# Two expert slots weighted together on ScalarE: one gelu, then two gates, then two diagonals

## The chip, the cores and the metric

The kernel runs on one core of one Trainium2 chip, in float32. The metric is the device time of one execution in microseconds, as the median of several runs. TensorE (PE) does the matmuls, VectorE (DVE), ScalarE (ACT) and GpSimd (POOL) the rest, and SyncE (SP) issues most plain DMAs; 16 DMA engines move the data.

## The reference

One inference step of a two-layer decoder for 512 prompt tokens and 8 sample tokens, width 1024. Layer 0 has a convolution and a gated linear attention, layer 1 a latent attention with a paged cache. After each of them comes an expert layer (PEER), which every token goes through:

```
def peer(h, w_q, sub_keys, u_tab, v_tab):
    q = (xf @ w_q).reshape(n, H_P, 2, D_HALF)                 # H_P = 8 heads
    s = jnp.einsum('nhcd,hckd->nhck', q, sub_keys)
    s_top, i_top = lax.top_k(s, TOPK)                         # TOPK = 16
    ...
    ids = i1 * N_KEYS + i2                                    # 16 experts of 16384
    gates = jax.nn.softmax(c_top, axis=-1)
    ...
        act = jax.nn.gelu(jnp.einsum('td,thkd->thk', xb, u_tab[ib]), approximate=False) * gb
        return jnp.einsum('thk,thkd->td', act, v_tab[ib])
```

So for each token, head and chosen expert a row u and a row v of 1024 numbers are fetched; the dot of the token with u goes through gelu, is multiplied by the gate, and weights v in the sum.

## The kernel before

The expert layers are `peer_layer` (from line 966), called once for each layer. The table holds u and v of an expert side by side, 2048 numbers or 8192 bytes. A **slot** is one expert for 128 tokens: one indirect DMA by POOL (line 1177, helper `gather`) brings 128 rows into one of `RING = 8` buffers of `rows`. There are 64 rounds of 16 slots (4 tiles of 128 prompt tokens x 8 heads, in each of the two layers) and 8 slots in each layer for the sample tokens, 1040 slots in all.

A slot then goes through four engines:

- VectorE (`dot`, line 1569) waits for the rows (`rows_in`) and makes the dot of u with the token, 128 numbers, into a column of `dots`; it signals `dotted`.
- ScalarE (`weigh`, lines 1291 to 1303) makes gelu of that column into `acts` (line 1297), times the gate into `gated` (line 1299), and scales a 64-wide unit matrix by it into `diag` (line 1303); each of the three waits for the one before through a semaphore (`gelud`, `gated_ready`), and the last signals `diag_ready`.
- TensorE (`experts`, line 1788) multiplies `diag` with v and adds it up in `acc`, 8 matmuls of 64x64 by 64x512 a slot; it signals `rows_used`. Sample slots have 8 narrower matmuls (line 1780).
- POOL waits in `gather` for `rows_used` of the slot 8 back and issues the next gather into the buffer that came free.

The order on each engine is written out by hand in loops over the rounds `n` and, within a round, over 8 groups `g` of `GROUP = 2` slots; a group is also called a pair here. The four small buffers `dots`, `acts`, `gated` and `diag` have four places, one for a pair. Between the pairs other work is hooked in: on TensorE the queries of a head two rounds ahead (`queries`, line 1720, 32 matmuls ahead of the first pair of a round, for 16 heads of a layer), their scores (line 1730), and in each group one step of the latent attention, which is computed alongside (`latent_round`, `sample_round`). On VectorE it is the top-16 routing, on ScalarE copies out of PSUM (`q_out`, `s_out`), an `exp` after the seventh pair of a round (line 1289), and steps of the attention. When ScalarE goes from another table function back to gelu, a table load of 1.28 us stands before line 1297. Near the end of layer 1 the queries of the sample tokens are made in 16 groups, each with a small matmul block (lines 1745 and 1755) and a copy on ScalarE (1269, 1278) ahead of the next pair. At the end of a layer `add_to_x` (line 1587) adds `acc` to x.

Of the kernel before, what the change touches and what calls it, by code (L numbers as in the profile page):

```python
# [18 lines left out]
ACT = mybir.ActivationFunctionType  # L19
# [934 lines left out]
GROUP = 2  # L954
# [11 lines left out]
def peer_layer(nc, w, layer, ident, x_sb, smp, out):  # L966
# [11 lines left out]
    with ExitStack() as ctx:  # L978
        def sb(name, shape, dt=F32):
            return ctx.enter_context(nc.sbuf_tensor(f"p{layer}_{name}", shape, dt))  # L980
# [48 lines left out]
        dots = sb("dots", [128, 4, GROUP])  # L1029
        acts = sb("acts", [128, 4, GROUP])  # L1030
        gated = sb("gated", [128, 4, GROUP])
# [18 lines left out]
        dotted, gelud, gated_ready, diag_ready, rows_used, acc_used = (sem(n) for n in ("dotted", "gelud", "gated_ready", "diag_ready", "rows_used", "acc_used"))  # L1050
# [22 lines left out]
        def first_slot(n):  # L1073
            return TOPK * n + (H_P if n >= SMP_AT else 0)
# [128 lines left out]
        def _(act):  # L1203
# [87 lines left out]
            def weigh(slot, gate, unit=unit64, n=64):  # L1291

                i = slot // GROUP
                for j in range(GROUP):
                    k = slot + j
                    act.wait_ge(dotted, k + 1)
                    nc.scalar.activation(acts[:, i % 4, j:j + 1], dots[:, i % 4, j:j + 1], ACT.Gelu).then_inc(gelud, 1)  # L1297
                    act.wait_ge(gelud, k + 1)
                    nc.scalar.mul(gated[:, i % 4, j:j + 1], acts[:, i % 4, j:j + 1], gate[:, j:j + 1]).then_inc(gated_ready, 1)  # L1299
                    act.wait_ge(gated_ready, k + 1)  # L1300
                    if i >= 4:
                        act.wait_ge(rows_used, k - 4 * GROUP + 1)
                    nc.scalar.mul(diag[:, i % 4, j, 0:n], unit[:], gated[:, i % 4, j:j + 1]).then_inc(diag_ready, 1)  # L1303
# [19 lines left out]
            def gelu(i):  # L1323
                n, k = divmod(GROUP * i - (H_P if GROUP * i >= SMP_SLOT else 0), TOPK)
                weigh(GROUP * i, gates[:, n % (AHEAD + 1), k:k + GROUP])

            def sample_slots():
                act.wait_ge(smp_step, 6)
                for g in range(H_P // GROUP):
                    weigh(SMP_SLOT + GROUP * g, smp_gates[:, GROUP * g:GROUP * g + GROUP], own_row, DEC_BATCH)  # L1330
                    if last_layer and g == 1:
                        end_square(3)
                        end_roots(slice(3, 4), 4)
# [24 lines left out]
            for n in range(NW):  # L1358
                m = n + AHEAD
                i = first_slot(n) // GROUP  # L1360
# [1710 lines left out]
```

## Time and profile before

| what | value |
|---|---|
| three runs, median (lowest to highest) | 3280.95 us (3280.48 to 3285.12) |
| profiled execution, its own time | 3285.56 us |
| span of that profile | 3282.7 us |
| busy: PE, DVE, ACT, POOL | 2449.5, 2181.5, 1564.4, 1238.6 us |
| moved by DMA | 1240.70 MB, of it 1128.34 MB in the queue of the gathers |
| mean granted clock of TensorE | 0.843 of full |

The span is what the profiler recorded from the first instruction to the last; the execution's own time is 2.9 us longer. Busy times are sums over instructions. The chain of waits in this profile names mostly the gathers (18% of the span), then the expert matmuls (6%) and the query matmuls (3%).

### The profile page before, as it was taken

The page shows a single profiled execution, that of the slowest core. Times are in us where ns is not written, and L with a number is a line of the kernel's source. Part 1 is how long each engine was busy: PE and PEld are TensorE (multiplying, and loading weights), DVE is VectorE, ACT ScalarE, POOL GpSimd, SP SyncE. Part 2 cuts the span into 40 slices and gives each one's busy share as a digit, 9 for nine tenths or more (in the row PEclk, how much of TensorE's full clock was granted, in tenths as well). Part 3 has the DMA queues.
Part 4 walks back from the last instruction along what each step waited for, and adds up shares of the span by engine and source line. Part 5 has one row for each costly group of instructions (what it writes and reads, how often), then busy time and mean ns, then how long its engine had stood idle before and what let it go on. Part 6 is the DMA issues. An engine that isn't in the chain of part 4 may idle for free. (4 is left out here: it accounts for less than half of the span.)

```text
span 3282.7 us, 44408 instructions
## 1 busy us (share of the span) xinstructions
PE 2449.5 (75%) x15335; PEld 1102.2 (34%) x15335; DVE 2181.5 (66%) x5413; ACT 1564.4 (48%) x4416; POOL 1238.6 (38%) x1114
## 2 busy tenths in 40 slices
PE   8988777656678787677775788887767878676565
PEld 7644422111124443242223244432434434222121
DVE  4873566776677677765765566887666666676566
ACT  3112344434455566533553355666355565564345
POOL 0110333444444344433441343444344444443342
PEclk9979877766689899887887799999889989987587
DMA  4022899999999999999997899999999999999998
GB/s 173 1 86 87 356 426 425 427 426 427 427 420 391 421 419 410 423 389 406 426 426 298 363 408 421 422 421 422 372 426 426 426 425 426 426 426 424 425 411 356
DMA packets 215854, 1240.70 MB, mean 378 GB/s; under 512 B 28015, under 2 KB 63503, under 8 KB 72773
## 3 DMA queue, kind: packets, MB, share of 16 engines
q0 software_dynamic: 154368, 1128.34, 82.1%
q1 hardware_dynamic: 59965, 108.63, 8.8%
q8 instruction: 121, 1.98, 0.2%
q10 hardware_dynamic: 1296, 0.90, 0.1%
q14 instruction: 104, 0.85, 0.1%
HBM read 1233.79 MB, written 4.46 MB: 377 GB/s over the span
## 5 line engine op out<-in xcount | busy, mean ns | idle before, releaser
L1788 PE MATMUL p_acc<-p_rows,p_diag 64*64 64x512 f32 x8192 | 1295.0, 737 | 660.1 <-ACT p_diag L1303 609.3
L1177 POOL DMA_INDIRECT p_rows<-in_peer_uv,p_ids x1024 | 1150.7, 1124 | 1674.2 <-PE p_acc L1788 1504.5
L1569 DVE CUSTOM_DVE_ANT_0 p_rows<-p_rows,p_x_n 128x1024 f32<-128x1024 f32 x1040 | 1258.0, 1223 | 703.9 <-DMA p_rows<-in_peer_uv,p_ids 670.7
L1297 ACT ACTIVATE p_acts<-p_dots 128x1 f32<-128x1 f32 x1040 | 210.3, 202 | 1143.3 <-DVE p_dots L1569 1106.9
L1788 PEld LDWEIGHTS p_acc<-p_rows,p_diag 64*64 64x64 f32 x8192 | 275.2, 152 | 1414.2 <-ACT p_diag L1303 1167.2
L1303 ACT ACTIVATE p_diag<-p_unit,p_gated 128x64 f32<-128x64 f32 x1024 | 357.5, 349 | 33.3
L1299 ACT ACTIVATE p_gated<-p_acts,p_gates 128x1 f32<-128x1 f32 x1024 | 302.9, 296 | 33.4
L1720 PE MATMUL p_q_banks<-p_xT,p_w_q 128*128 128x256 f32 (+3 forms) x1152 | 247.2, 377 | 21.6 <-DMA p_keys<-in_keysT 13.2
L1720 PEld LDWEIGHTS p_q_banks<-p_xT,p_w_q 128*128 128x128 f32 x1152 | 211.8, 206 | 59.1 <-issue 32.1
L1297 ACT ACT_TABLE_LOAD x132 | 169.4, 1283 | 5.7 <-DVE p_dots L1569 3.4
L2812 PE MATMUL r_bank<-ident,r_arena 128*128 128x128 f32 x512 | 76.8, 294 | 15.4 <-ACT s_share L2603 7.7
L541 DVE SCALAR_TENSOR_TENSOR a_conv<-a_u,a_conv_wc,a_conv 128x512 f32<-128x512 f32 x120 | 86.6, 795 | 0.0
L1569 DVE DVE_READ_ACCUMULATOR2_ANT p_dots<- 128x1 f32 x1040 | 85.8, 82 | 0.0
L688 PE MATMUL a_ps<-a_xT,a_w_in 128*128 128x260 f32 x384 | 85.7, 384 | 0.1
L2812 PEld LDWEIGHTS r_bank<-ident,r_arena 128*128 128x128 f32 x512 | 60.8, 150 | 66.5 <-issue 40.7
L1289 ACT ACT_TABLE_LOAD x64 | 82.1, 1283 | 1.1
L688 PEld LDWEIGHTS a_ps<-a_xT,a_w_in 128*128 128x128 f32 x384 | 72.5, 190 | 11.9 <-issue 0.4
L2363 PE MATMUL r_bank<-r_arena 128*128 128x256 f32 x192 | 56.4, 458 | 18.1 <-DMA r_arena<-in_c_w_out 18.1
L1241 ACT COPY p_qT<-p_q_banks 128x512 f32<-128x512 f32 (+1 forms) x36 | 19.2, 533 | 83.5 <-PE p_q_banks L1720 75.5
L727 PE MATMUL a_ps<-a_w_in,a_xT 128*128 128x512 f32 x128 | 56.5, 597 | 0.9 <-DVE a_u L528 0.9
L265 POOL TENSOR_TENSOR a_r<-a_r,a_head_gain 128x512 f32<-128x512 f32 x4 | 13.7, 3429 | 114.2 <-ACT a_r L339 114.2
L2363 PEld LDWEIGHTS r_bank<-r_arena 128*128 128x128 f32 x192 | 43.8, 234 | 38.2 <-DMA r_arena<-in_c_w_out 20.7
(417 smaller groups left out, 2707.4 us busy)
## 6 DMA issues: line engine op xcount, KB each, us to landing
p_w_q<-in_w_q_heads SPq DMA_DIRECT2D x35, 1024.0 KB
p_rows<-in_peer_uv,p_ids POOLq DMA_INDIRECT x1024
r_arena<-in_c_w_out SPq DMA_DIRECT2D x8, 1024.0 KB, 45.9
a_w_in<-in_ab_w_in SPq DMA_DIRECT2D x6, 1024.0 KB, 11.5
r_arena<-in_w_qx SPq DMA_DIRECT2D x16, 384.0 KB
r_arena<-in_c_w_in SPq DMA_DIRECT2D x2, 2688.0 KB, 13.4
r_arena<-in_w_q_heads SPq DMA_DIRECT2D x5, 1024.0 KB
p_keys<-in_keysT SPq DMA_DIRECT2D x35, 128.0 KB
```

The source lines that it names most:

```text
L541: ins = nc.vector.scalar_tensor_tensor(out=conv[:, c, 0:SEQ], in0=u[:, c, i:i + SEQ], scalar=conv_wc[:, c, i:i + 1], in1=conv[:, c, 0:SEQ] ...
L688: last = nc.tensor.matmul(ps[bank][:, 512 * b:512 * b + half], w_in[:, k, at:at + 128], xT[:, k, half_of(b)], start=(k == 0), stop=(k == K ...
L1177: nc.gpsimd.indirect_dma_start(out=rows[:, slot % RING, :], out_offset=None, in_=w[f"peer_uv{layer}"], in_offset=bass.IndirectOffsetOnAxis ...
L1289: nc.scalar.activation(ex[:], rel[:], ACT.Exp, accum_out=ex_sum[:]).then_inc(ex_ready, 1)
L1297: nc.scalar.activation(acts[:, i % 4, j:j + 1], dots[:, i % 4, j:j + 1], ACT.Gelu).then_inc(gelud, 1)
L1299: nc.scalar.mul(gated[:, i % 4, j:j + 1], acts[:, i % 4, j:j + 1], gate[:, j:j + 1]).then_inc(gated_ready, 1)
L1303: nc.scalar.mul(diag[:, i % 4, j, 0:n], unit[:], gated[:, i % 4, j:j + 1]).then_inc(diag_ready, 1)
L1569: nc.vector.tensor_tensor_reduce(rows[:, k % RING, 0:D_MODEL], rows[:, k % RING, 0:D_MODEL], x, 1.0, 0.0, ALU.mult, ALU.add, dots[:, slot ...
L1720: last = nc.tensor.matmul(q_banks[:, c, lo:hi], w_q[:, i % HEADS_IN, k, 128 * c:128 * c + 128], xT[:, k, lo:hi], start=(k == 0), stop=(k = ...
L1788: last = nc.tensor.matmul(acc[64 * c:64 * c + 64, 512 * r:512 * r + 512], diag[of, slot // GROUP % 4, j, :], rows[of, (slot + j) % RING, a ...
L2363: last = nc.tensor.matmul(banks[2 * (q % 2) + i][:, 0:256], oT[:, k, 128 * i:128 * i + 128], w_out[:, W_SLOTS - 1 - q, k, :], start=(k == ...
L2812: last = nc.tensor.transpose(bank[:, 256 * c + 128 * u:256 * c + 128 * u + 128], past[:, p % PAGES, at:at + 128], ident[:])
```

## The change

In `weigh` the loop over the two slots of a pair is split. One gelu over both columns waits until both dots are there. Then both gates are multiplied in without a wait between them, and then the two diagonals are made, each after its own gate. The semaphore `gelud` counts pairs instead of slots; `dotted`, `gated_ready` and `diag_ready` still count slots, and no other engine's code changes.

```diff
             def weigh(slot, gate, unit=unit64, n=64):
 
                 i = slot // GROUP
+                act.wait_ge(dotted, slot + GROUP)
+                nc.scalar.activation(acts[:, i % 4, :], dots[:, i % 4, :], ACT.Gelu).then_inc(gelud, 1)
+                act.wait_ge(gelud, i + 1)
+                for j in range(GROUP):
+                    nc.scalar.mul(gated[:, i % 4, j:j + 1], acts[:, i % 4, j:j + 1], gate[:, j:j + 1]).then_inc(gated_ready, 1)
                 for j in range(GROUP):
                     k = slot + j
-                    act.wait_ge(dotted, k + 1)
-                    nc.scalar.activation(acts[:, i % 4, j:j + 1], dots[:, i % 4, j:j + 1], ACT.Gelu).then_inc(gelud, 1)
-                    act.wait_ge(gelud, k + 1)
-                    nc.scalar.mul(gated[:, i % 4, j:j + 1], acts[:, i % 4, j:j + 1], gate[:, j:j + 1]).then_inc(gated_ready, 1)
                     act.wait_ge(gated_ready, k + 1)
                     if i >= 4:
                         act.wait_ge(rows_used, k - 4 * GROUP + 1)
                     nc.scalar.mul(diag[:, i % 4, j, 0:n], unit[:], gated[:, i % 4, j:j + 1]).then_inc(diag_ready, 1)
```

## Rows read from the trace of the kernel before

**Rows 1.** The page's head: the span, and busy time, share and instructions by engine.

```profile
span 3282.7 us, 44408 instructions
PE 2449.5 (75%) x15335; PEld 1102.2 (34%) x15335; DVE 2181.5 (66%) x5413; ACT 1564.4 (48%) x4416; POOL 1238.6 (38%) x1114
```

**Rows 2.** Groups by line: out<-in, count | busy us, mean ns | idle before, releaser.

```profile
L1788 PE MATMUL p_acc<-p_rows,p_diag 64*64 64x512 f32 x8192 | 1295.0, 737 | 660.1 <-ACT p_diag L1303 609.3
L1177 POOL DMA_INDIRECT p_rows<-in_peer_uv,p_ids x1024 | 1150.7, 1124 | 1674.2 <-PE p_acc L1788 1504.5
L1569 DVE CUSTOM_DVE_ANT_0 p_rows<-p_rows,p_x_n 128x1024 f32<-128x1024 f32 x1040 | 1258.0, 1223 | 703.9 <-DMA p_rows<-in_peer_uv,p_ids 670.7
L1297 ACT ACTIVATE p_acts<-p_dots 128x1 f32<-128x1 f32 x1040 | 210.3, 202 | 1143.3 <-DVE p_dots L1569 1106.9
...
L1720 PE MATMUL p_q_banks<-p_xT,p_w_q 128*128 128x256 f32 (+3 forms) x1152 | 247.2, 377 | 21.6 <-DMA p_keys<-in_keysT 13.2
...
L1297 ACT ACT_TABLE_LOAD x132 | 169.4, 1283 | 5.7 <-DVE p_dots L1569 3.4
```

**Rows 3.** Stretches: length, busy us (count) by engine, granted clock, DMA share, GB/s.

```profile
400.00:990.00 590.00, 397.49 (x2152) 113.96 (x2152) 409.47 (x1032) 259.70 (x806) 253.67 (x232) 0.74 1.01 426
990.00:1002.00 12.00, 11.48 (x72) 7.71 (x69) 6.73 (x12) 7.27 (x16) 3.41 (x4) 1.00 0.76 292
...
1450.00:1465.00 15.00, 12.02 (x56) 8.32 (x60) 4.24 (x13) 1.70 (x6) 2.02 (x2) 0.76 0.69 268
...
1740.00:1830.00 90.00, 55.41 (x316) 38.09 (x320) 42.55 (x138) 26.45 (x73) 18.56 (x23) 0.77 0.67 256
...
2345.00:2365.00 20.00, 12.56 (x52) 8.69 (x56) 6.19 (x24) 2.56 (x10) 3.54 (x4) 0.74 0.68 268
2365.00:3240.00 875.00, 627.14 (x4802) 258.64 (x4794) 577.72 (x1494) 467.72 (x1318) 372.19 (x329) 0.84 1.01 423
...
3124.00:3220.00 96.00, 63.50 (x484) 22.56 (x480) 52.75 (x113) 39.42 (x144) 39.65 (x38) 0.85 0.99 413
```

**Rows 4.** Time line of ACT (start us, us, instruction): two slots in a burst.

```profile
984.68 0.20 ACT L1297 ACTIVATE p_acts<-p_dots 128x1 f32<-128x1 f32 x1
984.92 0.30 ACT L1299 ACTIVATE p_gated<-p_acts,p_gates 128x1 f32<-128x1 f32 x1
985.25 0.35 ACT L1303 ACTIVATE p_diag<-p_unit,p_gated 128x64 f32<-128x64 f32 x1
985.50 0.19 ACT L1297 ACTIVATE p_acts<-p_dots 128x1 f32<-128x1 f32 x1
```

**Rows 5.** Time line: the last two slots of layer 0 and what follows.

```profile
1743.77 1.99 PE L1788 MATMUL p_acc<-p_rows,p_diag 64*64 64x512 f32 x8
...
1745.22 0.20 ACT L1297 ACTIVATE p_acts<-p_dots 128x1 f32<-128x1 f32 x1 [1.51 <-DVE p_dots L1569]
...
1746.18 1.69 PE L1788 MATMUL p_acc<-p_rows,p_diag 64*64 64x512 f32 x8 [0.43 <-ACT p_diag L1303]
...
1747.96 1.38 DVE L1587 TENSOR_TENSOR x_sb<-x_sb,p_acc 64x512 f32<-64x512 f32 x2
```

**Rows 6.** Time line of PE around a block of query matmuls.

```profile
985.65 3.69 PE L1788 MATMUL p_acc<-p_rows,p_diag 64*64 64x512 f32 x16 [5.20 <-ACT p_diag L1303]
...
990.17 7.07 PE L1720 MATMUL p_q_banks<-p_xT,p_w_q 128*128 128x256 f32 x32
997.17 3.66 PE L1788 MATMUL p_acc<-p_rows,p_diag 64*64 64x512 f32 x32
```

**Rows 7.** Time line of POOL: the first gather after that block.

```profile
998.56 0.94 POOL L1177 DMA_INDIRECT p_rows<-in_peer_uv,p_ids  x1 [7.98 <-PE p_acc L1788]
```

**Rows 8.** Time line of PE in the sample's query steps: one of 16 groups.

```profile
3184.56 1.95 PE L1788 MATMUL p_acc<-p_rows,p_diag 64*64 64x512 f32 x16 [1.32 <-ACT p_diag L1303]
```

**Rows 9.** Time line of PE: the last slot of the kernel.

```profile
3270.74 1.04 PE L1780 MATMUL p_acc<-p_rows,p_diag 128*8 128x256 f32 x8 [1.40 <-ACT p_diag L1303]
```

## The prediction

> **What bounds the kernel now.** I read the page's groups by line first, then the share of the DMA engines in stretches, and last the time line of each place where that share falls. In the groups no engine is full: TensorE (PE) is busy 75% of the span, VectorE (DVE) 66%, ScalarE (ACT) 48% [rows 1]. ACT's gelu stands idle 1143 us before its 1040 activations, and GpSimd (POOL) sits 1674 us before its 1024 gathers, nearly all of it waiting for the expert matmuls to give a ring buffer back [rows 2]. That looks like a chain over four engines, in which a later release would cost time. The stretches say otherwise. From 400 to 990 us the 16 DMA engines are busy 1.01 of the time at 426 GB/s, and from 2365 to 3240 us again 1.01 [rows 3]. The bound is the transport of the gathered expert rows. One slot brings 128 rows of 8192 bytes, 1.05 MB, which at 426 GB/s takes 2.46 us; eight of them, the ring, are 19.7 us. POOL waits because the ring is full, not because it is late.
>
> The DMA engines run dry only where PE is held up by another task: 990 to 1002 us, share 0.76, so 0.24 x 12 = 2.9 us; 1450 to 1465 us, 0.31 x 15 = 4.7 us; 2345 to 2365 us, 0.32 x 20 = 6.4 us; and around the turn from layer 0 to layer 1, 0.33 x 90 = 30 us [rows 3]. The first of these shows how: a block of 32 query matmuls lies 7.07 us on PE between two pairs of slots, the pairs' diagonals wait ready (32 matmuls, four slots, follow without a break, 3.66 us), and POOL's next gather starts at 998.56 after 7.98 us of waiting [rows 6, 7]. So a microsecond that the change adds costs time in three kinds of place: where DMA is dry, where its queue is nearly so, and at the two layer ends, where no later slot covers it.
>
> **Part 1: one gelu less per pair.** 1040 slots are 520 pairs, so 520 activations at 0.202 us go, 105 us of ACT's busy time [rows 2]. ACT is idle for half of the span [rows 1]; nothing of this is on the path. The second column adds one element per partition. The table loads before gelu stay: each stands where another function came before, always at the first slot of a pair as the helper orders it, and the change leaves these places alone. Most have no idle time before them (5.7 us over 132 [rows 2]), so they run ahead of the wait for the dot and stay under it.
>
> **Part 2: the wait for both dots.** Where rows arrive at DMA pace the second dot comes about 2.46 us after the first, and ACT stands idle before its gelu (1.51 us at 1745.22 [rows 5]); where VectorE is late and takes both together it comes about 1.2 us after. The first slot's diagonal is later by that. What is queued behind this wait on ACT was already behind the second slot of the pair, so it gains no new wait.
>
> **Part 3: the order gate, gate, diagonal, diagonal.** Before, a slot's gelu, gate and diagonal start at 984.68, 984.92 and 985.25, and the next gelu at 985.50 [rows 4]: diagonal 0.57 us after gelu, and the next instruction 0.25 us after a diagonal that is 0.35 us long, an overlap of 0.10. No row shows a gate directly behind a gate. With the same overlap it would start 0.30 - 0.10 = 0.20 us after the first, and the first diagonal 0.20 after that, by when the first gate's result is there. Its start is then 0.24 + 0.20 + 0.20 = 0.64 us after gelu, 0.07 more than before. The bounds: 0.57 (no cost, if the second gate hides in the first one's latency) and 0.87 (both at full length, 0.24 + 0.30 + 0.33). I take 0.64, since every row with work ready behind it shows the overlap. The second diagonal comes 0.25 later, at 0.89: in a burst 0.50 earlier than before (0.82 + 0.57 = 1.39), at DMA pace 0.32 later.
>
> The Trainium skill, "ScalarE: Activation LUTs", What ACT_TABLE_LOAD costs, says that back-to-back activations overlap by about 93 ns; the 0.10 above agrees for a diagonal with a gelu behind it, and no run yet shows it for two gates. By it the step is 0.06 us, without any overlap 0.30.
>
> **Part 4: PE does both slots in one go.** At DMA pace PE took slot k while k+1 was on its way. Now it takes both after the second dot, so k+1 waits for 0.07 us and then for the eight matmuls of slot k: 0.86 us at the full clock (3.66 us for four slots, 0.9 each [rows 6]), or 3.69 - 1.99 = 1.70 us at half clock (16 matmuls against 8 [rows 5, 6]). Ring buffers are therefore free 1.2 to 2.5 us later for the first slot of a pair and 0.9 to 1.8 us later for the second.
>
> **What of this is on the path.** In the saturated stretches nothing: of 19.7 us of ring, a row needs after its landing some 1.2 us dot, 1 us ACT, 1.1 to 2 us matmuls and 1 us gather issue, about 5 us, and 2.5 us more still leaves about 12 us of queued transfers, except behind query blocks.
> - *Behind query blocks and the other dry places.* The pair ahead of the block stands behind ACT's table loads, so both dots are done and only Part 3's 0.07 us counts; the slots after it wait for PE, not for ACT. Three places, 0.2 us. Bounds: -1 us (the second diagonal 0.50 us earlier in the two places where ACT ends the wait), +4 us.
> - *The sample's query steps, inside 3124 to 3220 us.* Here each of 16 groups is a chain on its own: experts on PE (16 matmuls, 1.95 us, after 1.32 us of idling for the diagonal [rows 8]), a small query block, a copy and the next gelu on ACT. The dots are long done. 16 x 0.07 = 1.1 us; DMA has a share of 0.99 there [rows 3] and holds back part of the chain, so I count half, 0.6 us. Bounds 0 and 16 x 0.30 = 4.8 us.
> - *End of layer 0.* The last slot's matmuls start 1746.18 and take 1.69 us, and the sums onto x follow at once at 1747.96 [rows 5]. With the pair in one go: 0.07 + 1.70 = 1.8 us, less about 0.1 for the clock that was rising there: 1.7 us. Bounds 0.3 (16 matmuls at full clock, 1.95 us) and 2.1.
> - *End of the kernel.* The same with narrow matmuls, 1.04 us for a slot [rows 9]: 0.07 + 0.86 = 0.9 us. Bounds 0.4 and 1.1.
>
> Sum: 0.2 + 0.6 + 1.7 + 0.9 = +3.4 us. The profiled execution took 3285.56 us, so 3289.0 on its scale. It lies 4.6 us above the median of the three runs, 3280.95, so the forecast for a median is 3284.4 us. A difference of less than 0.2%, 6.6 us, can't be told from no change in this kernel.
>
> **Rivals.**
> - *The ring runs dry behind the query blocks (slower).* There are 1152 / 32 = 36 blocks [rows 2], 32 of them among running slots. Each uses up the queue that was there; at 998.56 the wait has passed the point, DMA is dry. If at ten others less than about 1 us is left, the later release of Parts 2 and 4 (0.9 to 2.5 us) opens a gap of about 0.9 us at each: 9 + 3.4 = +12 us, 3293. For it: only 0.24 of 12 us was lost at the place shown, so its neighbours must be near the edge. Against: just ahead of a block the pairs are in a burst, where the delay is 0.07 us. It decides from the point where the delay exceeds what is left in the queue.
> - *PE's clock falls (slower).* It is at 0.74 of full from 400 to 990 us, where PE waits between single slots, and 1.00 at 990 to 1002, where it has work without a break [rows 3]. Fewer but longer idle times could send more query blocks to 1.2 GHz. A block is 7.07 us at the full clock; if half of its matmuls ran at half clock it would take some 3.5 us more, and at three or four blocks with little queue left that is +12 us beside the sum: 3296. The opposite is as open: 16 matmuls in one go may hold the clock up. The Trainium skill, "TensorE: Matmul & The Clock Gate", HAM oscillation, says that short work between waits lets the array fall back to half rate; it speaks against this change if the idle time counts and for it if the length of the burst does.
> - *ACT's bursts get shorter (faster).* Where ACT is late after table loads, the second diagonal and all that follows come 0.50 us earlier. If that chain is what empties the DMA queue, the dry time in mid-layer shrinks. That is 2.9 + 4.7 + 6.4 = 14 us in all; more can't be won there. If the half goes and some of the layer turn too: -8 us, 3273. Against: at each such place the row after shows PE as the late one, with four slots waiting.
>
> **Chances.** Forecast (+1 to +10 us, nearly all hidden) 0.61, of which 0.54 stay within 0.2%; ring dry 0.15; clock 0.09; ACT bursts 0.13; a faster or slower result by something else 0.02. So faster 0.13, same 0.56, slower 0.31. The forecast's own range is 3279 to 3290; with the rivals 3275 to 3297.
>
> **What would show it.** Gelu at line 1297 half as often at about the same length; two gates 0.20 us apart, the first diagonal 0.64 us after gelu; POOL's idle time unchanged in sum, while its gathers come in pairs; DMA share 1.01 in the long stretches as before, and the dry stretches no longer than 1 us more each; slot matmuls always 16 in a row. The turn from layer 0 later by 1.7 us against its last landing. I am wrong if new dry stretches appear behind query blocks, if the clock in 400 to 990 us leaves 0.74 by more than 0.05, or if the diagonals come 0.87 us after gelu and the stretch of the sample's query steps grows by 4 us.

## The result, and the profile after

Over 15 runs of each, the changed kernel takes 3291.39 us in the median (3284.25 to 3294.53), the kernel before 3281.76 us (3279.25 to 3285.27). The ratio is 1.0028, 95% interval 1.0020 to 1.0035: 9.6 us slower, where +3.4 us was forecast. That is inside the stated range and beyond the 0.2% below which I had put more than half of the chance.

The profiled execution of the changed kernel took 3290.41 us, 4.9 us more than the one of before; so of the 9.6 us a comparison of the two traces can show about half. First the page's head and its groups by line, which answer to [rows 1, 2]:

```profile
span 3288.4 us, 43888 instructions
PE 2373.8 (72%) x15335; PEld 1116.0 (34%) x15335; DVE 2180.1 (66%) x5413; ACT 1300.6 (40%) x3896; POOL 1278.6 (39%) x1114
...
L1177 POOL DMA_INDIRECT p_rows<-in_peer_uv,p_ids x1024 | 1191.4, 1163 | 1647.9 <-PE p_acc L1789 1449.4
L1789 PE MATMUL p_acc<-p_rows,p_diag 64*64 64x512 f32 x8192 | 1242.8, 733 | 764.1 <-ACT p_diag L1304 754.8
...
L1295 ACT ACTIVATE p_acts<-p_dots 128x2 f32<-128x2 f32 x520 | 105.8, 203 | 1434.9 <-DVE p_dots L1570 1433.7
...
L1295 ACT ACT_TABLE_LOAD x132 | 169.4, 1283 | 10.6 <-DVE p_dots L1570 8.3
```

Gelu is issued half as often at the same 0.20 us, ACT is busy 264 us less, and nothing of it is won: its wait for dots before gelu has grown from 1143 to 1435 us. The instruction order of the other engines is the old one. Now the stretches of [rows 3] in the changed kernel (length, busy us by engine, granted clock, DMA share, GB/s):

```profile
400.00:990.00 590.00, 364.53 (x2151) 123.05 (x2153) 408.28 (x1031) 198.13 (x688) 258.52 (x230) 0.81 1.01 423
990.00:1002.00 12.00, 12.00 (x70) 8.01 (x66) 6.08 (x11) 5.00 (x17) 2.39 (x3) 0.88 0.91 376
...
1450.00:1465.00 15.00, 7.86 (x35) 5.30 (x36) 4.16 (x16) 1.16 (x5) 2.10 (x3) 0.77 0.71 286
...
2345.00:2365.00 20.00, 10.51 (x49) 6.64 (x42) 6.10 (x20) 1.18 (x6) 3.28 (x5) 0.74 0.61 245
2365.00:3240.00 875.00, 607.68 (x4787) 263.07 (x4789) 572.83 (x1485) 388.26 (x1162) 393.49 (x327) 0.86 1.01 421
3124.00:3220.00 96.00, 62.92 (x468) 22.37 (x472) 55.89 (x121) 32.50 (x124) 40.43 (x36) 0.83 0.99 407
```

The DMA share is 1.01 as before in the two long stretches, but they move 423 instead of 426 and 421 instead of 423 GB/s. A loss of 3 in 426 over 590 us is 4 us. The share, which the prediction read as "saturated", doesn't see it. A difference of 3 GB/s in one stretch proves nothing alone: from 2900 to 3180 us the same two traces read 421 before and 424 after.

One block of query matmuls shows the mechanism at its plainest; in size it is not typical. On PE, the kernel before (start us, us, instruction, idle before):

```profile
475.63 2.29 PE L1788 MATMUL p_acc<-p_rows,p_diag 64*64 64x512 f32 x16 [1.36 <-ACT p_diag L1303]
477.86 7.39 PE L1720 MATMUL p_q_banks<-p_xT,p_w_q 128*128 128x264 f32 x32
```

and the changed kernel at the same block:

```profile
478.37 3.69 PE L1789 MATMUL p_acc<-p_rows,p_diag 64*64 64x512 f32 x16 [3.48 <-ACT p_diag L1304]
481.99 8.46 PE L1721 MATMUL p_q_banks<-p_xT,p_w_q 128*128 128x264 f32 x32
490.39 3.66 PE L1789 MATMUL p_acc<-p_rows,p_diag 64*64 64x512 f32 x32
```

The block waits in PE's order behind the pair ahead of it, and that pair is now late: it starts 2.7 us later, the block 4.1 us later, and the block ends at 490.4 instead of 485.2. Of these 5.2 us, 1.4 are the pair's matmuls, now without a break and at half clock (3.69 against 2.29 us) and 1.1 the block itself (8.46 against 7.39 us); the rest is the start of the pair. ACT's time line of the kernel before, with that pair:

```profile
473.31 1.28 ACT L1297 ACT_TABLE_LOAD   x1
474.67 0.20 ACT L1297 ACTIVATE p_acts<-p_dots 128x1 f32<-128x1 f32 x1
...
475.87 0.20 ACT L1297 ACTIVATE p_acts<-p_dots 128x1 f32<-128x1 f32 x1 [0.29 <-DVE p_dots L1569]
```

and of the changed kernel:

```profile
474.77 1.28 ACT L1295 ACT_TABLE_LOAD   x1
477.36 0.20 ACT L1295 ACTIVATE p_acts<-p_dots 128x2 f32<-128x2 f32 x1 [1.31 <-DVE p_dots L1570]
477.60 0.48 ACT L1298 ACTIVATE p_gated<-p_acts,p_gates 128x1 f32<-128x1 f32 x2
477.99 0.57 ACT L1304 ACTIVATE p_diag<-p_unit,p_gated 128x64 f32<-128x64 f32 x2
```

The load begins 1.46 us later, because pair 7 was late as well. It is over at 476.05, but the second dot isn't there, so ACT waits another 1.31 us. Before, the first slot had its gelu right behind the load and the second followed 1.2 us later. (The two gates take 0.48 us together, so they do start about 0.19 us apart.) Of the 26 pairs that have a query block directly behind them, ACT waits like this, 0.68 to 2.19 us, ahead of 21 in the changed kernel; ahead of the other five both dots were done.

POOL's next gather, before and after:

```profile
486.56 1.78 POOL L1177 DMA_INDIRECT p_rows<-in_peer_uv,p_ids  x1 [6.78 <-PE p_acc L1788]
```

```profile
491.78 0.94 POOL L1177 DMA_INDIRECT p_rows<-in_peer_uv,p_ids  x1 [8.48 <-PE p_acc L1789]
```

And what the DMA engines do around it. Before:

```profile
480.00:500.00 20.00, 15.86 (x104) 7.80 (x106) 10.97 (x27) 7.92 (x29) 8.94 (x8) 0.95 1.01 426
400.00:480.00 80.00, 55.05 (x323) 19.48 (x323) 52.32 (x133) 33.58 (x108) 35.03 (x32) 0.79 1.01 426
```

After:

```profile
480.00:500.00 20.00, 19.71 (x120) 10.59 (x112) 11.21 (x26) 6.00 (x25) 8.19 (x9) 0.89 0.97 387
400.00:480.00 80.00, 51.79 (x317) 20.70 (x319) 51.30 (x132) 25.63 (x93) 34.80 (x30) 0.83 1.01 418
```

From 480 to 500 us the rate falls from 426 to 387 GB/s, 39/426 x 20 = 1.8 us of transport, while the share only goes from 1.01 to 0.97; from 400 to 480 it is 8/426 x 80 = 1.5 us at an unchanged share of 1.01. How much is lost at one block differs from trace to trace: `wait_only` below, slower by as much, moves 419 GB/s from 400 to 480 us and 425 from 480 to 500. Behind which blocks the time goes is therefore read further down from all slots, and not from this one.

The two ends came as worked out. The last slots of layer 0, VectorE's read of the last dot and PE, in the changed kernel, to be set beside [rows 5]:

```profile
1746.25 0.08 DVE L1570 DVE_READ_ACCUMULATOR2_ANT p_dots<- 128x1 f32 x1
...
1747.38 3.50 PE L1789 MATMUL p_acc<-p_rows,p_diag 64*64 64x512 f32 x16 [1.78 <-ACT p_diag L1304]
```

The matmuls end 1750.88 - 1746.33 = 4.55 us after the dot. Before, gelu started at 1745.22, 0.04 after its dot, and the matmuls ended at 1747.87: 2.69 us. So +1.9 us, forecast 1.7. At the end of the kernel the last pair, first gelu in the kernel before, to be set beside [rows 9], then the changed kernel:

```profile
3269.82 0.20 ACT L1297 ACTIVATE p_acts<-p_dots 128x1 f32<-128x1 f32 x1 [1.57 <-DVE p_dots L1569]
```

```profile
3274.60 0.20 ACT L1295 ACTIVATE p_acts<-p_dots 128x2 f32<-128x2 f32 x1 [1.27 <-DVE p_dots L1570]
...
3275.56 1.90 PE L1781 MATMUL p_acc<-p_rows,p_diag 128*8 128x256 f32 x16 [0.48 <-ACT p_diag L1304]
```

The matmuls end 2.86 us after gelu's start, against 3270.74 + 1.04 - 3269.82 = 1.96 before: +0.9 us, as forecast.

### The profile page after: what moved, and what is told of

Its sections match the earlier page's. It is cut to its first block and busy times, and to the rows that moved or that the text cites. A ratio compares the mean times of both kernels' runs of the same rounds, so it can differ in the third digit from the quotient of the medians.

```text
span 3288.4 us, 43888 instructions
## 1 busy us (share of the span) xinstructions
PE 2373.8 (72%) x15335; PEld 1116.0 (34%) x15335; DVE 2180.1 (66%) x5413; ACT 1300.6 (40%) x3896; POOL 1278.6 (39%) x1114
## 5 line engine op out<-in xcount | busy, mean ns | idle before, releaser
L1177 POOL DMA_INDIRECT p_rows<-in_peer_uv,p_ids x1024 | 1191.4, 1163 | 1647.9 <-PE p_acc L1789 1449.4
L1789 PE MATMUL p_acc<-p_rows,p_diag 64*64 64x512 f32 x8192 | 1242.8, 733 | 764.1 <-ACT p_diag L1304 754.8
L1789 PEld LDWEIGHTS p_acc<-p_rows,p_diag 64*64 64x64 f32 x8192 | 304.4, 153 | 1425.5 <-ACT p_diag L1304 1079.9
L1295 ACT ACTIVATE p_acts<-p_dots 128x2 f32<-128x2 f32 x520 | 105.8, 203 | 1434.9 <-DVE p_dots L1570 1433.7
L1304 ACT ACTIVATE p_diag<-p_unit,p_gated 128x64 f32<-128x64 f32 x1024 | 292.3, 332 | 0.0
L1721 PE MATMUL p_q_banks<-p_xT,p_w_q 128*128 128x256 f32 (+3 forms) x1152 | 244.9, 374 | 23.4 <-DMA p_keys<-in_keysT 15.0
L1298 ACT ACTIVATE p_gated<-p_acts,p_gates 128x1 f32<-128x1 f32 x1024 | 245.6, 287 | 16.8
L1295 ACT ACT_TABLE_LOAD x132 | 169.4, 1283 | 10.6 <-DVE p_dots L1570 8.3
```

What stands on the lines that cost most here:

```text
L1177: nc.gpsimd.indirect_dma_start(out=rows[:, slot % RING, :], out_offset=None, in_=w[f"peer_uv{layer}"], in_offset=bass.IndirectOffsetOnAxis ...
L1295: nc.scalar.activation(acts[:, i % 4, :], dots[:, i % 4, :], ACT.Gelu).then_inc(gelud, 1)
L1721: last = nc.tensor.matmul(q_banks[:, c, lo:hi], w_q[:, i % HEADS_IN, k, 128 * c:128 * c + 128], xT[:, k, lo:hi], start=(k == 0), stop=(k = ...
L1789: last = nc.tensor.matmul(acc[64 * c:64 * c + 64, 512 * r:512 * r + 512], diag[of, slot // GROUP % 4, j, :], rows[of, (slot + j) % RING, a ...
```

## The experiments

Each ran beside the kernel before on the same chip, and its ratio is to that kernel before; 0.001 is 3.3 us. Three chips were used, one for `wait_only` and the first three mixed kernels, one for `pairs78_old`, `pairs78_new` and the two `split` kernels, one for the rest.

### Is it the wait or the new order?

`wait_only` adds one line to the kernel before and keeps its order:

```diff
                 i = slot // GROUP
+                act.wait_ge(dotted, slot + GROUP)
                 for j in range(GROUP):
                     k = slot + j
-                    act.wait_ge(dotted, k + 1)
```

> Keeps the old order (gelu, gate, diagonal, slot by slot, two gelus) and adds only the wait for both dots ahead of the pair. Theory R (the gather ring): the rows are held longer because of the wait, so the queue of gathers runs shallow behind query blocks; then this alone costs as much as the change or a little more, +9 to +14 us, since the second diagonal of a pair comes at 1.39 us after the wait instead of 0.89. Theory L (the forecast: only the layer ends and small terms): +3 to +4 us. Theory O (the new order of gates and diagonals costs the time, not the wait): within 2 us of the kernel before.

Measured: 3287.96 us beside 3279.69, ratio 1.0034 (1.0022 to 1.0046). The wait alone costs what the change costs; theory O falls. One gelu for two slots and gates ahead of diagonals are worth nothing that can be measured either way, although they take 216 us off ACT's busy time (1516.2 us in this kernel, 1300.6 in the changed one).

### Is it the ends of the layers, or the pairs ahead of the query blocks?

Three kernels that mix both orders in `weigh`, by the place of the pair. The diff is that of `ends_old`, where all pairs but a layer's last are taken together; in `g67_old` `joint` holds for the first six pairs of a round of eight, in `g67_new` for the last two:

```diff
+                joint = slot + GROUP != TOPK * NW + H_P
+                if joint:
+                    act.wait_ge(dotted, slot + GROUP)
+                    nc.scalar.activation(acts[:, i % 4, :], dots[:, i % 4, :], ACT.Gelu).then_inc(gelud, GROUP)
...
+                    if not joint:
+                        act.wait_ge(dotted, k + 1)
+                        nc.scalar.activation(acts[:, i % 4, j:j + 1], dots[:, i % 4, j:j + 1], ACT.Gelu).then_inc(gelud, 1)
```

> The changed kernel, with the last pair of each expert layer weighted slot by slot as before. Theory L: the two ends carry 2.6 of the loss, so 2.6 us less than the changed kernel's +9.6, and if the rest of the forecast were right +1. Theory R: the ends matter little, +7 to +9 us.

> The changed kernel, with the last two pairs of each round (the ones ahead of a query block, pairs 7 and 8 of 8) slot by slot as before; pairs 1 to 6 together. Theory R, as the trace after suggests it (the block starts only when the pair ahead is done, so a late pair delays the block and all behind it): most of the loss goes, +2 to +4 us. If the loss comes from ring buffers held longer everywhere: three quarters of it stay, +7 us.

> The opposite: only the last two pairs of each round together, the first six slot by slot as before. Theory R with the block delayed by the pair ahead: most of the loss is here, +6 to +8 us. If buffers held longer everywhere are the cause: a quarter, +2 to +3 us.

Measured: `ends_old` 3306.52 us, ratio 1.0077 (1.0065 to 1.0090); `g67_old` 3283.11, 1.0014 (1.0005 to 1.0023); `g67_new` 3307.50, 1.0081 (1.0069 to 1.0093). Two of the three are 25 us or more slower than before, although `ends_old` weights all pairs but one in each layer in the order of the changed kernel. No theory had that. Its table loads before gelu (group by line, ACT):

```profile
L1297 ACT ACT_TABLE_LOAD x132 | 169.4, 1283 | 226.0 <-DVE p_dots L1577 225.7
```

They stand idle 226 us waiting for the dots, against 10.6 us in the changed kernel. The other difference is the increment: `then_inc(gelud, GROUP)`, 2 instead of 1. With it the wait for the dots comes ahead of the table load, and the load's 1.28 us are no longer under the wait but behind it. So these three measure two things at once. They were made again with an increment of 1 and a count of gelus kept in the program:

```diff
-                    nc.scalar.activation(acts[:, i % 4, :], dots[:, i % 4, :], ACT.Gelu).then_inc(gelud, GROUP)
-                    act.wait_ge(gelud, slot + GROUP)
+                    nc.scalar.activation(acts[:, i % 4, :], dots[:, i % 4, :], ACT.Gelu).then_inc(gelud, 1)
+                    gelus[0] += 1
+                    act.wait_ge(gelud, gelus[0])
```

`ends_old2` (all pairs together except the last one of a layer):

> The changed kernel with the last pair of each layer slot by slot, and gelu's signal with an increment of 1, so that the table loads run ahead of the wait again (in ends_old they stood behind it, and it took +25 us). Theory L: +7 (the 2.6 us of the two ends go). Theory R or C: +7 to +9. Theory T (the table load): 15 us or more below ends_old.

Measured: 3288.86 us beside 3279.00, ratio 1.0027 (1.0017 to 1.0037), 17.7 us less than `ends_old`. The row of the loads is again

```profile
L1299 ACT ACT_TABLE_LOAD x132 | 169.4, 1283 | 10.9 <-DVE p_dots L1581 8.7
```

So theory T holds: the increment was worth 17.7 of the 27 us, and what is left is the loss of the change. The forecast's claim that the two ends carry most of the loss falls: with both ends as before it is the same as the whole change's 1.0028. Whether the ends' 1.9 and 0.9 us are in the time can't be told; theory L's +7 and theory R's +7 to +9 both lie inside the interval, +5.6 to +12.1 us.

`pairs78_old` (the last two pairs of each round slot by slot, the other six together), `pairs78_new` (its opposite) and `pair8_new` (only the last pair of each round together). The four pairs of sample slots count as pairs 1 to 4. So only the last pair of layer 0 is an eighth pair; the last one of the kernel is not, although the expectation for `pair8_new` counts both.

> As g67_old (last two pairs of each round slot by slot, pairs 1 to 6 together), but gelu signals with an increment of 1 in both orders, so that the table load runs ahead of the wait again. g67_old, whose 54 loads ahead of a joint gelu stood behind the wait, cost +4.6. Theory R with the block delayed by the pair ahead: 0 to +3 us. Buffers held longer everywhere: +7 us.

> The opposite, with an increment of 1: only the last two pairs of each round together. In g67_new (+26 us) the table loads of these pairs stood behind the wait. Theory R with the block delayed by the pair ahead: +6 to +9 us. Held longer everywhere: +2 to +3 us. Theory T (the table load behind the wait made the +26): the part above +9 goes; if it stays above +20, something else than the load is wrong with the mixed kernels.

> Only the last pair of each round together, all others slot by slot. That pair decides when the next query block starts. If the block's start is what costs: most of the +5 us of pairs78_new, +3 to +5 us. If it is the buffers that both pairs hold: half of it, +2 to +3 us. The forecast's 0.07 us at each block: within 2 us of the kernel before (with the two layer ends, which are such pairs, 2.6).

| kernel | pairs of a round taken together | ratio to before (95%) | us |
|---|---|---|---|
| changed kernel | all 8 | 1.0028 (1.0020 to 1.0035) | +9 |
| `pairs78_old` | 1 to 6 | 1.0005 (0.9996 to 1.0014) | +2 |
| `pairs78_new` | 7 and 8 | 1.0015 (1.0006 to 1.0024) | +5 |
| `pair8_new` | 8 | 1.0030 (1.0020 to 1.0040) | +10 |

Six of eight pairs together cost nothing measurable; the eighth alone costs as much as all. That pair 8 without pair 7 costs more than both was not expected by any theory; the two intervals touch between 1.0020 and 1.0024, and I leave it open whether pair 7 helps (its second diagonal comes earlier, and `exp` and two table loads stand between it and pair 8) or the two results only lie apart by chance.

An eighth pair differs from the others in two ways: table loads stand before its gelu, and a query block may stand behind its matmuls on PE. Only 26 of the 64 rounds end ahead of a block, though: the blocks stand ahead of rounds 0 to 5 and 14 to 21 of each layer, and round 0 has no pair ahead of it. The table loads for `exp` come in rounds without a block too. The traces tell the two apart. For each slot, take the start of VectorE's dot in both traces; the difference is how late the kernel runs at that slot. This table shows by how many us it grows from the first slot of each stretch to the first of the next, against the kernel before (sums before rounding):

| rounds | blocks | changed | `wait_only` | `pair8_new` | `pairs78_new` | `pairs78_old` |
|---|---|---|---|---|---|---|
| layer 0, 0 to 5 | yes | 3.2 | 2.2 | 4.4 | 2.4 | 0.0 |
| layer 0, 6 to 13 | no | -0.8 | -0.7 | -0.8 | -1.1 | 0.2 |
| layer 0, 14 to 21 | yes | 1.4 | 2.4 | 2.2 | 5.2 | -0.2 |
| layer 0, 22 to end | no | -2.7 | -1.3 | -0.7 | -0.6 | -2.1 |
| turn to layer 1 | - | -2.0 | -2.8 | -0.5 | -3.1 | -2.7 |
| layer 1, 0 to 5 | yes | 2.4 | 2.7 | 4.2 | 3.5 | 0.1 |
| layer 1, 6 to 13 | no | 2.7 | -1.1 | -2.0 | -1.9 | -0.5 |
| layer 1, 14 to 21 | yes | 0.2 | 0.5 | 1.4 | -0.2 | -0.5 |
| layer 1, 22 to end | no | 0.3 | 1.4 | 0.2 | 3.1 | 0.6 |
| with blocks, sum | | 7.2 | 7.7 | 12.2 | 10.9 | -0.6 |
| all others, sum | | -2.5 | -4.5 | -3.8 | -3.7 | -4.5 |

These are single traces, and places that an edit doesn't touch differ by 2 or 3 us (the turn in `pairs78_old`). But all four kernels that make the eighth pair wait lose 7 to 12 us in the rounds with blocks and nothing in sum elsewhere, and the one that doesn't loses nothing there. So the place is the eighth pair ahead of a query block, with what belongs to the block (the scores and copies of its head), which these runs don't tell apart. The three stretches with the clear losses are those of layer 0 and the first of layer 1; from round 14 of layer 1 on, the blocks cost little.

### Is it the reserve in the ring of row buffers?

`before_r7` and `after_r7` change one size in either kernel:

```diff
-RING = 8
+RING = 7
```

> The kernel before with a ring of 7 row buffers instead of 8. Sets the scale for the next one: 2.46 us less of queued transfers. Theory R: the shallow places get shallower, +15 to +50 us. If no place is short of buffers: within 3 us.

> The changed kernel with a ring of 7. Theory R: with less reserve the later release costs more, difference to before_r7 +15 to +40 us. Theory C (the loss comes through chains in which PE's own order is late: layer ends, the loads of the output weights, the sample's query steps, without the ring): the difference stays +8 to +11 us.

Measured: `before_r7` 3320.47 us, ratio 1.0119 (1.0104 to 1.0135); `after_r7` 3346.90 us, 1.0200 (1.0186 to 1.0214). Their difference is 26.4 us, 2.7 times that of the change with eight buffers. Theory R had 15 to 40, theory C 8 to 11. The stretches show where it builds up (`before_r7`):

```profile
340.00:700.00 360.00, 249.16 (x1310) 86.53 (x1308) 232.43 (x595) 145.81 (x466) 143.94 (x128) 0.73 0.97 398
700.00:990.00 290.00, 196.56 (x1042) 48.37 (x1042) 201.17 (x494) 127.78 (x392) 130.47 (x117) 0.72 1.01 422
...
1002.00:1450.00 448.00, 358.71 (x2066) 169.00 (x2065) 312.86 (x851) 246.59 (x705) 181.07 (x159) 0.89 0.99 403
...
2385.00:2900.00 515.00, 398.25 (x3082) 190.68 (x3082) 339.74 (x888) 293.53 (x799) 221.93 (x196) 0.87 0.99 412
2900.00:3180.00 280.00, 183.21 (x1296) 54.28 (x1296) 180.28 (x464) 131.43 (x377) 116.25 (x99) 0.74 1.01 425
```

and the same in `after_r7`:

```profile
340.00:700.00 360.00, 237.11 (x1300) 91.11 (x1300) 228.39 (x589) 111.43 (x396) 140.97 (x127) 0.80 0.95 392
700.00:990.00 290.00, 171.53 (x1010) 50.63 (x1010) 199.64 (x486) 96.32 (x333) 130.35 (x116) 0.78 1.01 421
...
1002.00:1450.00 448.00, 351.77 (x2038) 170.91 (x2037) 307.90 (x837) 203.95 (x617) 178.81 (x156) 0.88 0.97 397
...
2385.00:2900.00 515.00, 379.94 (x2989) 188.64 (x2988) 331.36 (x876) 238.92 (x684) 222.75 (x191) 0.89 0.99 407
2900.00:3180.00 280.00, 175.23 (x1342) 61.50 (x1346) 180.93 (x470) 112.01 (x337) 113.17 (x98) 0.78 1.01 425
```

From 340 to 700, 1002 to 1450 and 2385 to 2900 us, where query blocks run, the change takes 6, 6 and 5 GB/s away (5.4, 6.7 and 6.3 us of transport). From 2900 to 3180 us, without such blocks, it takes nothing, and from 700 to 990, with one or two of them, 1 GB/s, though pairs are taken together there as well. Equal times are not equal work, though, once one kernel is behind the other. By slots, as in the table above, `after_r7` falls behind `before_r7` by 19.6 us in the rounds with blocks (6.5, 6.8, 3.2 and 3.1) and by 4.4 us in all others, of which 4.7 in rounds 6 to 13 of layer 1. So with a smaller reserve the later release costs more, and mostly at the blocks; what costs time in rounds 6 to 13 of layer 1, here and in the changed kernel, these runs don't show.

### Does a shorter stall give the time back?

`split_before` and `split_after` cut the query block of either kernel in two, 16 matmuls ahead of the first pair of a round and 16 behind it (`queries` gets the halves it is to do; its own change is left out here):

```diff
                 if head is not None:
-                    queries(head, "both")
+                    queries(head, "both", (0,))
                 for g in range(GROUPS):
                     experts(...)
+                    if g == 0 and head is not None:
+                        queries(head, "both", (1,))
```

> The kernel before, with each block of 32 query matmuls cut in two: 16 ahead of the first pair of the round, 16 behind it. The stall behind which the gather queue runs shallow is half as long (3.5 us instead of 7). Theory R: faster than before by what the shallow places cost there, -2 to -8 us. Theory L: within 2 us of the kernel before.

> The changed kernel with the same cut. Theory R: with twice the reserve at each block the change costs less: difference to split_before +2 to +6 instead of +9.6. Theory L and every theory in which the loss is not at the blocks: the difference stays +9 to +10.

Measured: `split_before` 3268.24 us beside 3281.04, ratio 0.9965 (0.9951 to 0.9978), faster than both kernels; `split_after` 3277.69 us, 0.9992 (0.9983 to 1.0001). That the cut gains 12.8 us says that the blocks' stall costs time in the kernel before already. But the difference between the two is 9.4 us, as large as without the cut, and there theory R was wrong: it expected 2 to 6. The runs of the two don't overlap (3267.0 to 3270.7 and 3275.3 to 3281.0 us). The place is still the same: by slots `split_after` falls behind `split_before` by 9.8 us in the rounds with blocks, 7.2 of them in rounds 14 to 21 of layer 0, and by 2.6 us elsewhere. That fits a half block which still waits behind the late pair. In the single traces of these two the stretch from 340 to 700 us no longer loses anything (`split_before`, then `split_after`):

```profile
340.00:700.00 360.00, 249.79 (x1374) 86.75 (x1376) 239.64 (x607) 150.37 (x484) 149.91 (x135) 0.75 0.99 416
```

```profile
340.00:700.00 360.00, 235.26 (x1365) 89.03 (x1367) 240.03 (x608) 115.51 (x416) 154.19 (x134) 0.79 1.00 418
```

while later stretches lose more. One place outside the blocks is seen in the uncut kernels too, where PE waits for a load of the output weights; that load is issued by SP after a step of PE, and its transfer shares the DMA engines. Before:

```profile
2352.44 6.67 PE L2363 MATMUL r_bank<-r_arena 128*128 128x256 f32 x16 [8.10 <-DMA r_arena<-in_c_w_out]
```

and after, where the same row waits longer and an earlier one of the same stretch has begun to wait:

```profile
2334.91 3.72 PE L2364 MATMUL r_bank<-r_arena 128*128 128x256 f32 x16 [0.93 <-DMA r_arena<-in_c_w_out]
...
2355.53 6.67 PE L2364 MATMUL r_bank<-r_arena 128*128 128x256 f32 x16 [9.49 <-DMA r_arena<-in_c_w_out]
```

1.39 + 0.93 = 2.3 us more, in a chain from PE to SP to DMA to PE that doesn't run through the ring. It lies in rounds 6 to 13 of layer 1, where `split_after` loses 4.0 us and the changed kernel 2.7. Whether this chain is the reason was not tried.

## Why the prediction was right or wrong

- **The bound** was named rightly (transport of the gathered rows). What was missed is how much the DMA share can tell: 1.01 was taken for full rate. The rate was 426 GB/s at its best and 387 at a share of 0.97 in the changed kernel. The reserve was also taken too large: "about 12 us of queued transfers" would be left, but from 360 to 1500 us the kernel before had on average 3.6 slots issued and not yet moved, 8.8 us at 2.46 us each, and the changed one 3.3.
- **Part 1** held: half the gelus at 0.20 us, no gain, 132 table loads, 10.6 us idle before them. Its condition, loads ahead of the wait, turned out to be worth more than the change: where an increment of 2 broke it, up to 18 us went with it.
- **Part 3** held in size: two gates in 0.48 us, diagonal 0.63 us after gelu at 477.36 to 477.99 (forecast 0.64), and `wait_only` shows the order itself to be worth nothing. The Trainium skill, "ScalarE: Activation LUTs", What ACT_TABLE_LOAD costs, gives an overlap of about 93 ns for activations back to back; two gates of 0.29 us in 0.48 us overlap by 0.10, so here it agrees for two gates as well. (With the 0.30 us of [rows 4] for a gate that figure makes the step 0.08 us, an estimate, and not the 0.06 of the prediction; nothing hangs on it.)
- **Part 4** held: 16 matmuls in a row, 3.69 us at half clock.
- **The step that failed** is "Behind query blocks and the other dry places": "both dots are done and only Part 3's 0.07 us counts", 0.2 us in all, bound +4. Both dots were done ahead of 5 of the 26 blocks. The pair of [rows 4], the only one looked at there, is one of the five. In the kernel before, the first gelu of the eighth pair started ahead of the second dot at 21 of the 26. In the changed kernel ACT then waited 0.68 to 2.19 us for it, and behind it the block and everything after it on PE. `pair8_new` puts the price of the eighth pairs at +10 us. This was the first rival, ring dry behind the blocks, priced at +12 with a chance of 0.15. Its stated objection, that pairs ahead of a block come in a burst, was wrong, since in a burst the dots are still 1.2 us apart. Its count was off too: of the 36 blocks of [rows 2], 8 are half blocks ahead of a layer's first slot, and 28, not 32, lie among running slots. It had also expected dry gaps, and no larger ones are seen at the place that it names. From 990 to 1002 us the share rose from 0.76 to 0.91, in part because the block there starts 2.9 us later (993.09 against 990.17), but from 990 to 1008 us it is 0.84 and 0.88.
- **The two ends** were sized rightly in the trace (1.9 and 0.9 us, forecast 1.7 and 0.9), and with `ends_old2` their sum of 2.8 can't be seen in the time. They were three quarters of the forecast's sum. In the one trace of each, the last slot of layer 0 ends 3.0 us later and PE takes the first slot of layer 1 only 0.3 us later, at 1813.5 instead of 1813.2. The delay is still whole at the third query block of layer 1 (1784.79 against 1781.71) and mostly gone at the fourth (1791.90 against 1791.10), where ACT had waited for a DMA before (idle for 7.83 us ahead of its copy at 1789.40). So a term that is sized rightly at its place can be taken up by a wait behind it; the prediction didn't look past the sums onto x.
- **The clock rival** did not come either. The granted clock from 400 to 990 us rose from 0.74 to 0.81, beyond the 0.05 that I had set, with the time slower; `pair8_new` lost 10 us at 0.74 and `pairs78_old` 2 us at 0.78. The query matmuls, on which the rival's price rested, took 244.9 us in sum against 247.2 before. The Trainium skill, "TensorE: Matmul & The Clock Gate", HAM oscillation, says that short matmul work between waits starts at half clock each time. The pair at 478.37 agrees: after 3.48 us of idling its 16 matmuls took 3.69 us, half clock. Over the stretch, fewer and longer bursts still went with the higher clock.
- **The ACT rival** (faster) did not come. `wait_only` and the changed kernel differ by the burst's 0.50 us and not measurably in time.

The number was in the range by luck: it lies outside the forecast's own 3279 to 3290, and only the rivals had widened that to 3297. The likeliest case was not what happened.

## What to carry to other kernels

Where one engine works through a fixed order, ask which of its instructions stands ahead of its longest other task: a microsecond there delays the whole task and all buffers behind it, while the same wait at the first six pairs of a round cost nothing that could be measured. Look at all such places and not at one: the block that was read before was among the few where the wait is free. Judge a saturated transport by its rate and not by its busy share, and test the reserve by taking one buffer away: it made this effect 2.7 times as large. Halving the long task (`split_before`) gave more, 12.8 us, than the batching could have.

## What the runs showed of the hardware that was not expected

- A DMA queue that runs short loses rate before it shows idle time. In the kernel before, from 360 to 1500 us in steps of 2 us, take the bytes of the gathers issued less the bytes moved. With three to five slots' worth left (373 steps) the engines moved 424 GB/s at a share of 1.01, and a packet took 277 ns. With one to two left (41 steps) it was 404 GB/s at 1.00 and 293 ns, and with none to one left (13 steps) 298 GB/s at 0.78.
- A table load stands ahead of its activation's wait when that activation signals with an increment of 1, and behind the wait with an increment of 2: 10.9 against 226 us of idling before 132 loads, and 17.7 us of the kernel's time. By which rule it is placed, these runs don't show.
